# A two-layer trunk on one core: another order of work between the first layer's experts and the second layer's input projection

## The diff under test

The first rows of all three tiles are read before the wait for the last scatter. TensorE transposes the cache's latent ahead of the first four unread products, and two instead of four unread products follow the expansion. ScalarE takes tile 0's sum of squares and evacuates tile 0 ahead of the first key unit. VectorE adds the first rows of tile 1 ahead of the second rows of tile 0, normalizes and evacuates tile 0 ahead of the first key unit, and adds both rows of tile 2 ahead of the norm of tile 1.

```diff
@@ sync
             first_rows_stored(0)
-            load_first_rows(0, 0)
+            for t in range(NT):
+                load_first_rows(0, t)
             second_rows_stored(0)
             load_second_rows(0, 0)
-            load_first_rows(0, 1)
             load_second_rows(0, 1)
             for n, (k0, k1) in enumerate(((0, 3), (3, 6), (6, 8))):
                 load(U_WIN1 + n, (k1 - k0) * ODD_IN,
                      A["l1_w_in"][k0 * P:k1 * P, :].rearrange("(k p) n -> p k n", p=P), k1 - k0)
-            load_first_rows(0, 2)
             load_second_rows(0, 2)
@@ tensor
+            transpose_c(3)
             keep_running(4, 2)
-            transpose_c(3)
             expand(0)
             expand(1)
-            keep_running(4, 2)
+            keep_running(2, 2)
             transpose_h(2, h3, 0)
@@ scalar
-            unit(0)
             rms(2, (0,))
             evac_h(2, hT, 0)
+            unit(0)
             rms(2, (1,))
@@ vector
             gate_first_rows(0, 0)
             add_first_rows(0, 0)
+            gate_first_rows(0, 1)
+            add_first_rows(0, 1)
             add_second_rows(0, 0)
+            gate_first_rows(0, 2)
+            norm(2, 0)
+            add_first_rows(0, 2)
+            evac_h(2, hT, 0)
             unit(0)
-            norm(2, 0)
-            gate_first_rows(0, 1)
-            evac_h(2, hT, 0)
-            add_first_rows(0, 1)
             add_second_rows(0, 1)
-            gate_first_rows(0, 2)
+            add_second_rows(0, 2)
             norm(2, 1)
             unit(1)
             evac_h(2, hT, 1)
-            add_first_rows(0, 2)
-            add_second_rows(0, 2)
             read_c(0)
```

## What the kernel has to compute

```python
def trunk_layer(x, cond, p, mixer, rope, ctx):
    sh1, sc1, g1, sh2, sc2, g2 = adaln(cond, p['w_ada'], p['b_ada'])
    h = rms_norm(x, p['g_norm1']) * (1 + sc1) + sh1
    y, state = mixer(h, p, rope, ctx)
    x = x + g1 * y
    h = rms_norm(x, p['g_norm2']) * (1 + sc2) + sh2
    x = x + g2 * hier_moe(h, p)      # two experts per token
    return x, state

def odd_mixer(h, p, rope, ctx):      # layer 1
    z = h @ p['w_in']
    cq, ckv, kpe = jnp.split(z, (C_Q_LORA, C_Q_LORA + C_KV_LORA), axis=-1)
    ...
    k, v = mla_expand(ckv, kpe, p['w_ukv'], p['g_k'])
    ...
        kc, vc = mla_expand(ctx[0], ctx[1], p['w_ukv'], p['g_k'])   # the cache
    ...
```

## The kernel as it stood

| what | us |
|---|---|
| three runs | 956.57, 960.00, 960.75 |
| median | 960.0 |
| the profiled execution's own time | 960.92 |
| its span | 959.1 |
| TensorE busy | 904.0 (94%) |
| VectorE busy | 423.1 (44%) |
| ScalarE busy | 236.2 (25%) |

### Its profile

How to read it: one execution, slowest core, us unless ns; L and a number is a source line. 1 busy time by engine, 2 the same in 40 slices (tenths; PEclk the granted TensorE clock), 3 DMA queues, 4 the chain that set the end, 5 groups by cost and what they waited for, 6 DMA issues and landing times.

```text
span 959.1 us, 14553 instructions
## 1 busy us (share of the span) xinstructions
PE 904.0 (94%) x5503; PEld 498.4 (52%) x5503; DVE 423.1 (44%) x1231; ACT 236.2 (25%) x603; POOL 118.7 (12%) x129
## 2 busy tenths in 40 slices
PE   6999999999899999989889998999998999999895
PEld 3435446547455555554356663555564555555442
DVE  3112486356633262322373576655665323523215
ACT  4020144111111111111244446343311111111111
POOL 1000000100222222221100000000101222221210
PEclk9999999999999999999999999999999999999999
DMA  9999799826999999999780027911789999999985
GB/s 374 401 411 417 288 421 417 335 90 268 372 386 415 395 416 417 417 417 404 272 340 31 0 88 281 390 42 44 258 346 354 399 420 401 416 418 417 418 349 206
DMA packets 60181, 310.50 MB, mean 324 GB/s; under 512 B 12252, under 2 KB 13788, under 8 KB 30152
## 3 DMA queue, kind: packets, MB, share of 16 engines
q1 hardware_dynamic: 46144, 284.91, 74.0%
q0 software_dynamic: 12816, 22.94, 6.5%
q10 hardware_dynamic: 1152, 1.72, 0.5%
HBM read 307.52 MB, written 23.35 MB: 345 GB/s over the span
## 4 chain that ended last, share of the span: by engine, by line
PE 78%; DMA 9%; DVE 8%; ACT 2%; issue 1%; SPq 0%; ACTq 0%; DVEq 0%; POOLq 0%
PE psum L981 21%; PE psum L994 10%; PE psum L1244 6%; DMA ring<-in_l_w 6%; PE psum L1472 3%; PE psum L930 3%; PE psum L1367 3%; PE psum L828 3%; PE psum L917 3%; PE psum L961 3%; PE psum L1376 2%; PE psum L987 2%; DMA ring<-in_l_w_ada 2%; PE psum L1408 2%; PE psum L764 2%; PE psum L1435 1%
## 5 line engine op out<-in xcount | busy, mean ns | idle before, releaser
L981 PE MATMUL psum<-ring,scratch 128*64 128x256 f32 x1744 | 205.4, 387 | 11.5 <-DMA ring<-in_l_w 7.1
L981 PEld LDWEIGHTS psum<-ring,scratch 128*64 128x64 f32 x1744 | 128.5, 139 | 73.4 <-issue 18.3
L2416 DVE TENSOR_TENSOR scratch<-scratch,psum 64x256 f32<-64x256 f32 x64 | 27.2, 424 | 274.8 <-ACT scratch L1665 274.6
L994 PE MATMUL psum<-ring,scratch 128*64 128x512 f32 x464 | 112.2, 604 | 3.6 <-ACT scratch L1669 2.7
L2908 POOL DMA_INDIRECT expert_rows<-scratch,slot_rows x64 | 63.8, 996 | 334.4 <-ACT scratch L1679 312.1
L1665 ACT ACTIVATE scratch<-psum 64x256 f32<-64x256 f32 x64 | 24.0, 375 | 245.0 <-PE psum L981 245.0
L1679 ACT COPY scratch<-psum 128x512 f32<-128x512 f32 x64 | 37.5, 585 | 137.4 <-PE psum L994 137.4
L1244 PE MATMUL psum<-ring,scratch 128*128 128x512 f32 (+1 forms) x168 | 63.6, 533 | 0.0
L994 PEld LDWEIGHTS psum<-ring,scratch 128*64 128x64 f32 x464 | 28.5, 136 | 49.0 <-issue 42.5
L1244 PEld LDWEIGHTS psum<-ring,scratch 128*128 128x128 f32 x168 | 31.1, 191 | 29.7 <-issue 28.7
L2398 DVE COPY scratch<-psum 128x512 f32<-128x512 f32 x64 | 41.4, 686 | 7.8 <-PE psum L943 6.8
(11 more groups left out here) (411 smaller groups left out, 1266.0 us busy)
## 6 DMA issues: line engine op xcount, KB each, us to landing
ring<-in_l_w SPq DMA_DIRECT2D x108, 1024.0 KB, 16.0
ring<-in_l_w_rows SPq DMA_DIRECT2D x56, 1024.0 KB, 13.6
ring<-in_l_w_ada SPq DMA_DIRECT2D x39, 1024.0 KB, 13.4
ring<-in_ada_first SPq DMA_DIRECT2D x8, 1024.0 KB, 15.7
ring<-in_l_w_o SPq DMA_DIRECT2D x8, 1024.0 KB, 18.3
scratch<-expert_rows SPq DMA_DIRECT2D x10, 512.0 KB, 5.1
ring<-in_l_w_in SPq DMA_DIRECT2D x4, 1024.0 KB, 19.6
spare<-in_l_w SPq DMA_DIRECT2D x4, 1024.0 KB, 9.3
```

The costliest lines, as they stand in the source:

```text
L981: last = nc.tensor.matmul(ps[64 * n:64 * n + 64, 2 + par, 0:DE], mine[:, k, :], part(w, k * DE, DE), start=k == 0, stop=k == KD - 1)
L994: last = nc.tensor.matmul(ps[64 * n:64 * n + 64, 5 + par, :], hhT[:, par, k, :], part(w2, k * D + n * 512, 512), start=k == 0, stop=k == 1)
```

## A guess before measuring

The prediction took the seam as a relay of TensorE and VectorE, with VectorE the tighter. Work moved ahead, less savings, 3.7 - 2.3 - 0.7, gave about 0.7 us longer: 960.7 us, range 957.0 to 964.5.

## Timing with the edit

About level: a run takes 0.41% more time than it did.

The changed kernel takes 962.52 us (median of 19 runs) against 958.44 us for the kernel before in the same sessions (19 runs). The ratio is 1.0041, with a 95% interval of 1.0028 to 1.0055: slower by 3.9 us, between 2.7 and 5.3. One run of each, at 1,843.45 and 1,550.33 us, was a slow one and is not in the ratio.

The account below looks back on a forecast made before the run.

Parts of the forecast that it names:

- 0.7 us more at the end of the seam: End of the seam: 3.7 - 2.3 - 0.7 = about 0.7 us longer, carried by TensorE nearly whole to the kernel's end.
- The reads delaying the scatter: Last scatter: two further 512 KB reads in flight delay it and tile 0's second rows; 3 to 5 us, about 965.5 us.
- VectorE starting about 1.4 us sooner: VectorE in the seam: the earlier start, with less idling, pays for some 2.3 us of tile 2's 3.7 us additions.
- Idling about 0.9 us less: VectorE before tile 0's second rows: its 0.86 us idle goes, part of the 2.3 us paid back.
- the 1.4 us predicted: Tile 1's evacuation, which TensorE waits for, was to end near 496.4 us instead of 494.98.
- the first key unit as work that now stands ahead of tile 1's norm: VectorE: tile 0's key unit, beside tile 2's additions, was listed as now ahead of tile 1's norm; no size given.
- Tile 2 ready ahead of time: TensorE before tile 2's transposes: tile 2 is ready early, which removes the 0.68 us wait there.
- Tile 0 projected 1.5 us sooner: TensorE: tile 0's projection was to start about 1.5 us before its 484.73 us, its norm no longer behind the first key unit.

## Review

### Why the prediction held in its range and missed in its sum

The prediction was 960.7 us, no change that matters, in a range of 957.0 to 964.5; the kernel measured 962.52 us, ratio 1.0041. The range held, and so did the size: 0.41% lies within the 0.5% that was called no change, though its interval, 0.28 to 0.55%, excludes zero and reaches past 0.5%. The sum did not: it had 0.7 us more at the end of the seam, and the seam, counted from the end of the last expert's products to tile 2's first transpose, grew by 3.48 us (39.02 against 35.54). That the time still came within 1.8 us of the forecast is in part luck: the forecast started from 960.0 us, the median of three runs, where 19 runs of the same kernel gave 958.44.

The main cause is that the two early 512 KB reads are in flight when the last scatter is issued and slow it: the next read follows it by 5.45 us instead of 2.72, which holds back tile 0's second rows. With the early reads alone, in the old order, the kernel was already slower by 0.34% (0.15 to 0.52%) and its seam 2.96 us longer. With their bytes taken out of the changed kernel 0.12% was left (-0.06 to 0.30%), an interval that includes no change. The new order has a smaller price of its own: without those bytes the seam of the profiled execution was still 1.83 us longer than before. The two overlap, since 2.96 + 1.83 is 4.79 us and both together made 3.48; so the reads account for 1.65 to 2.96 us of it, by which of the two is counted first.

**The reads delaying the scatter.** The prediction named this as its strongest counter-case, 3 to 5 us and 965.5 us, but kept it out of the likeliest sum. The mechanism was right and its weight was wrong. Of 2.60 us of delay (5.45 us against 2.85 without the bytes), 1.65 us reached the end of the seam in the changed kernel (39.02 us against 37.37), because VectorE had the first rows of tile 1 to work on meanwhile and waited only 2.03 us for tile 0's second rows. In the old order, with nothing to do but wait, VectorE waited 3.54 us instead of 0.86, and the same reads lengthened the seam by 2.96 us; 0.68 us of that passed through products of TensorE at a lower clock.

**VectorE starting about 1.4 us sooner.** Counted in the seam, it started on the first rows of tile 0 1.01 us sooner in the changed kernel and 0.67 us sooner without the bytes of the two reads. The move of the cache's transposes did free VectorE early (it finished at 465.45 us), but the first rows of tile 0 had not arrived: in the changed kernel it then waited 2.50 us for them. The sum took the end of the earlier work for the start and left out the landing of the data.

**Idling about 0.9 us less.** The wait of 0.86 us for tile 0's second rows grew to 2.03 us in the changed kernel. It did go when the reads' bytes were taken out, but about half of it came back elsewhere: the largest piece was a new wait of 0.59 us for ScalarE's squares of the first key unit, which now follow the evacuation of tile 0. Without the bytes, tile 1's evacuation ended 2.67 us later in the seam than before, against the 1.4 us predicted: 3.73 us of work moved ahead of it, less 0.67 us of earlier start; the 0.39 us that is left over is the idling saved. The prediction also listed the first key unit as work that now stands ahead of tile 1's norm; it stood there in the kernel before as well, and the sum held nothing for it.

**Tile 2 ready ahead of time.** This held: the wait of 0.68 us before its transposes vanished, and tile 1's evacuation to tile 2's transposes took 6.96 us instead of 7.80, 0.84 us less. Taken together, without the bytes: 3.73 - 0.67 - 0.39 - 0.84 = 1.83 us where 0.7 was predicted; 1.65 us for the bytes make 3.48.

**Tile 0 projected 1.5 us sooner.** It began 1.08 us later in the seam, since its norm stood behind the late second rows; without the bytes it began 0.57 us sooner.

**The clock.** The prediction had no word on it. TensorE's clock fell to 1.2 GHz for between 6 and 7 us and tile 0's products took 9.60 us instead of 7.05. In the changed kernel this looks like the loss and is not: VectorE ended the norm of tile 1 at 492.41 us, and TensorE took up tile 1's transposes at 492.47. With two more filler products the clock stayed at 2.4 GHz, the products took 7.05 us, and TensorE then waited 2.40 us for the same norm; the seam measured 39.04 us.

That SyncE's reads and GpSimd's scatter meet on common engines is stated in the Trainium skill, "DMA: Bandwidth & Descriptors", section "Issuing engines are not separate DMA queues": DMAs from the sync and GpSimd engines run on the same 16 DMA engines and interleave. The trace agrees in so far as GpSimd's scatter took 2.72 us behind one of SyncE's early 512 KB reads and 5.45 us behind three.

### What to carry to other kernels

A read that is ready early is not free when a small write on the critical path is issued while it is in flight: put into the sum what the reads do to the landing of that write, not only what they bring forward. When a chain on one engine is moved forward, start it at the later of two times, the end of the engine's earlier work and the landing of its data. A row that has grown, such as products at half the clock, costs only what the next wait behind it doesn't give back; putting it right and looking at that wait tells.

### What the runs showed of the hardware

The scatter's delay is not in proportion to the bytes read beside it: with the first rows of one, two and three tiles read early it took 2.72, 3.44 and 5.45 us, so the second 512 KB cost it 0.7 us (in one execution) and the third 2.0 us. In the changed kernel the three reads were issued between 462.16 and 463.83 us and the scatter at 465.86, so reads of which the last was issued 2 us earlier still held it up: even tile 0's first rows, read first, ended VectorE's wait only at 467.95. How the transfers take turns was not measured.

The clock can fall after two short waits of TensorE. In the changed kernel without the early reads' bytes it idled 1.84 us behind two filler products, ran transposes, and idled 1.60 us; the granted clock was at 0.53 of full speed in the window that follows:

```profile
478.00:480.00 2.00, 0.71 (x7) 0.47 (x5) 1.87 (x5) 1.25 (x4) 0.00 (x0) 1.00 0.99 399
480.00:482.00 2.00, 1.69 (x3) 1.09 (x4) 1.17 (x3) 1.50 (x4) 0.00 (x0) 0.53 0.10 37
```

In the changed kernel with four filler products it idled 1.80 and 1.60 us at the same places and the clock stayed at 1.00. In the old order with the early reads, four filler products also stood ahead, it idled 1.98 and 1.60 us, and the clock fell:

```profile
484.00:486.00 2.00, 2.00 (x5) 1.13 (x4) 1.97 (x2) 0.00 (x0) 0.00 (x0) 0.50 0.73 197
```

The Trainium skill, "TensorE: Matmul & The Clock Gate", section "What's actually happening", says that the clock follows how busy the engine has recently been. The three runs agree in so far as the one with four filler products and the shorter waits kept its clock. What decides it between them was not isolated.
